# One GpSimd instruction per weight unit in place of several, and a later load of the new values, in a decoder step

**Trace summary.** One profiled execution on the slowest core, in us unless ns is written; L12 is line 12 of the kernel. 1 busy time (PEld: TensorE's weight loads), 2 busy tenths in 40 slices (PEclk: granted clock), 3 DMA queues, 4 the chain that ended last, 5 costly groups with the idle time before them and its releaser, 6 DMA issues.

```text
span 1869.7 us, 29387 instructions
## 1 busy us (share of the span) xinstructions
PE 1699.5 (91%) x12869; PEld 1562.2 (84%) x12873; DVE 734.1 (39%) x1185; ACT 452.6 (24%) x633; POOL 693.5 (37%) x584
## 2 busy tenths in 40 slices
PE   7999999999986999778799977876699999999998
PEld 6999999999846999666587755554699999999998
DVE  6322012333026599476674433320454323012221
ACT  4121111222252234201233323321123211112111
POOL 2443355454202245743054332222144434443432
PEclk9999999999788999887799988877799999999999
DMA  6232333333101223201322266797522322333222
GB/s 166 69 91 63 88 106 107 99 106 124 47 27 61 68 81 91 68 26 42 119 71 76 69 231 260 284 338 267 220 89 70 91 75 67 96 91 82 70 78 83
DMA packets 194529, 203.61 MB, mean 109 GB/s; under 512 B 7249, under 2 KB 180369, under 8 KB 185953
## 3 DMA queue, kind: packets, MB, share of 16 engines
q1 hardware_dynamic: 174064, 105.56, 19.7%
q0 software_dynamic: 12832, 80.29, 12.0%
q10 hardware_dynamic: 7504, 15.88, 2.3%
HBM read 187.21 MB, written 14.30 MB: 108 GB/s over the span
## 4 chain that ended last, share of the span: by engine, by line
PE 83%; DVE 6%; DMA 5%; issue 3%; ACT 2%; POOL 2%; ACTq 0%; SPq 0%; DVEq 0%; POOLq 0%
PE ps L1499 23%; PE ps L1501 22%; PE ps L1500 22%; PE ps L1905 3%; DMA v_page<-in_cache_v,kv_row 3%; DMA k_page<-in_cache_k,kv_row 2%; PE ps L1922 1%; PE ps L1983 1%; PE ps L1856 1%; PE ps L1874 1%; PE ps L1865 1%; PE ps L1790 1%; DVE k_lev L1247 1%; PE ps L1512 1%; PE ps L1629 1%
## 5 line engine op out<-in xcount | busy, mean ns | idle before, releaser
L461 POOL TENSOR_TENSOR w_lo<-raw,w_hi 128x512 fp32r<-128x512 f32 (+1 forms) x398 | 522.0, 1340 | 880.3 <-ACT w_hi L597 880.3
L1499 PE MATMUL ps<-n_lo,w_hi 128*128 128x288 f32 x1824 | 544.4, 298 | 1.1 <-ACT qT L696 1.0
L1500 PE MATMUL ps<-n_hi,w_lo 128*128 128x288 f32 x1824 | 538.8, 295 | 0.0
L1501 PE MATMUL ps<-n_hi,w_hi 128*128 128x288 f32 x1824 | 537.1, 294 | 0.0
L1499 PEld LDWEIGHTS ps<-n_lo,w_hi 128*128 128x128 f32 x1824 | 342.7, 188 | 15.9 <-issue 15.1
L1501 PEld LDWEIGHTS ps<-n_hi,w_hi 128*128 128x128 f32 x1824 | 344.2, 189 | 0.0
L1500 PEld LDWEIGHTS ps<-n_hi,w_lo 128*128 128x128 f32 x1824 | 343.4, 188 | 0.1
L597 ACT ACTIVATE w_hi<-raw 128x2048 fp32r<-128x2048 f32 (+1 forms) x108 | 187.8, 1739 | 269.2 <-PE ps L1501 268.5
L1499 PE MATMUL ps<-hid_lo,w_hi 128*128 128x288 f32 x704 | 208.8, 297 | 0.0
L1500 PE MATMUL ps<-hid_hi,w_lo 128*128 128x288 f32 x704 | 207.7, 295 | 0.0
L1501 PE MATMUL ps<-hid_hi,w_hi 128*128 128x288 f32 x704 | 207.0, 294 | 0.0
(11 more groups left out here) (295 smaller groups left out, 2395.2 us busy)
## 6 DMA issues: line engine op xcount, KB each, us to landing
raw<-in_w_in SPq DMA_DIRECT2D x23, 1024.0 KB, 5.3
raw<-in_ffn_w_gate SPq DMA_DIRECT2D x44, 512.0 KB, 4.0
raw<-in_ffn_w_up SPq DMA_DIRECT2D x44, 512.0 KB, 5.3
raw<-in_ffn_w_down SPq DMA_DIRECT2D x32, 704.0 KB, 4.6
scratch_g<-g_out POOLq DMA_DIRECT2D x8, 576.0 KB, 3.1
gates<-scratch_g ACTq DMA_DIRECT2D x4, 1152.0 KB, 8.8
raw<-in_w_out SPq DMA_DIRECT2D x4, 1024.0 KB, 5.3
scratch_x<-xT ACTq DMA_DIRECT2D x1, 2304.0 KB, 11.9
```

The costliest lines, as they stand in the source:

```text
L461: ins = pool.tensor_tensor(w_lo[:, u % NRAW, part], raw[:, u % NRAW, part], w_hi[:, u % NW, part].bitcast(F32), ALU.subtract)
L1499: pe.matmul(dst, hi, x_lo, start=first, stop=False)
L1500: pe.matmul(dst, lo, x_hi, start=False, stop=False)
L1501: return pe.matmul(dst, hi, x_hi, start=False, stop=last)
```

**Timings so far.**

| what | value |
|---|---|
| median of 3 runs | 1860.99 us (1857.73 to 1871.5) |
| profiled execution, its own time | 1871.5 us |
| profiled execution, span | 1869.7 us |
| mean granted TensorE clock | 0.935 |
| TensorE matmul busy | 1699.5 us (91%) |
| VectorE busy | 734.1 us (39%) |
| ScalarE busy | 452.6 us (24%) |
| GpSimd busy | 693.5 us (37%) |
| chain that ended last: PE / DVE / DMA / POOL | 83% / 6% / 5% / 2% |

**Task.**

```python
def decoder_layer(x, pos, attend, s0, ffn1, mix, ffn2):
    x = x + 0.5 * swiglu(rms_norm(x, ffn1[0]), ffn1[1], ffn1[2], ffn1[3])
    y, k, v, ik, s_new = mixer_block(rms_norm(x, mix[0]), pos, attend, s0, *mix[1:])
    x = x + y
    x = x + 0.5 * swiglu(rms_norm(x, ffn2[0]), ffn2[1], ffn2[2], ffn2[3])
    return x, k, v, ik, s_new

def mixer_block(h, pos, attend, s0, w_in, q_norm, k_norm, lb, o_norm, w_proj_attn, w_proj_hgrn, w_out):
    ...
    (q, k, v, iq, ik, iw, hq, hf, hi, hg, ga, gb) = jnp.split(h @ w_in, IN_OFFSETS, axis=-1)
    ...
    attn = attend(q, k, v, iq, ik, iw, pos).reshape(B, T, WIDTH_A)
    ...
    merged = jax.nn.sigmoid(ga) * (attn @ w_proj_attn) + jax.nn.sigmoid(gb) * (o.reshape(B, T, WIDTH_B) @ w_proj_hgrn)
    return merged @ w_out, k, v, ik, s_new
```

**Change tried.** Three edits. The subtraction that makes `w_lo` becomes one instruction over the unit's whole width, in place of one for every 512 elements. The two multiplications that scale a gate become one, with `rms` read twice through a broadcast view. The DMA that loads `v_new` is issued by ScalarE at the start of sample attention, in place of in the last iteration of prompt attention; between the two places stand the last copies of prompt attention and the `w_hi` copy of the unit after the next.

```diff
@@ lows, on GpSimd
-                    for at in range(0, n, 512):
-                        part = slice(at, min(at + 512, n))
-                        ins = pool.tensor_tensor(w_lo[:, u % NRAW, part], raw[:, u % NRAW, part],
-                                                 w_hi[:, u % NW, part].bitcast(F32), ALU.subtract)
-                    ins.then_inc(S("w_lo_done"), 1)
+                    pool.tensor_tensor(w_lo[:, u % NRAW, :n], raw[:, u % NRAW, :n], w_hi[:, u % NW, :n].bitcast(F32),
+                                       ALU.subtract).then_inc(S("w_lo_done"), 1)
@@ attention_pages, on GpSimd
-                    for a in range(2):
-                        ins = pool.tensor_tensor(part[:, a, :], part[:, a, :], rms[:, :], ALU.mult)
-                    ins.then_inc(S("gate_scaled"), 1)
+                    pool.tensor_tensor(part, part, rms[:, :].unsqueeze(1).to_broadcast([P, 2, T]),
+                                       ALU.mult).then_inc(S("gate_scaled"), 1)
@@ prompt_attention, on ScalarE
-                    if n == 4 * HA - 1:
-                        act.wait_ge(S("pp_dots"), 4 * HA)
-                        act.dma_start(v_new[:, :], out[7][0].rearrange("b q h d -> (b q) (h d)")).then_inc(S("v_new_back"), 16)
@@ sample_attention, on ScalarE
             def sample_attention():
 
+                act.wait_ge(S("pp_dots"), 4 * HA)
+                act.dma_start(v_new[:, :], out[7][0].rearrange("b q h d -> (b q) (h d)")).then_inc(S("v_new_back"), 16)
                 def keys(pair):
```

**Estimate beforehand.** TensorE, busy 91% of the span, was taken to bound the kernel. 1860.99 - 0.7 (handover) + 0 (late load) gave about 1860; with about 1 us lost to stalls, 1861 us, range 1850 to 1873 (8 in 10).

**Outcome.** The kernel now needs 0.81% more time.

The changed kernel takes 1881.12 us (median of 9 runs, 1870.69 to 1886.6). The kernel before, timed beside it, takes 1868.58 us (9 runs, 1857.73 to 1880.76). The ratio is 1.0081, with a 95% interval of 1.0056 to 1.0106: a loss of 15.1 us (10.5 to 19.7, the ratio less one times 1868.58). The two medians alone differ by 12.5 us; the text goes by the ratio, which has an interval.

A forecast was written before the change was run, and what follows sets the result against it.

The forecast's parts named there:

- The merged instructions save GpSimd some 70 us: GpSimd, all units: one w_lo instruction in place of four saves 0.5 to 0.9 us a unit, mostly idle time anyway.
- The later load of the new values: Handover to sample attention: v_new waits for the w_hi copy; TensorE starts 3.5 us later, inside 7.99 us of later waiting.
- the handover gains 0.7 us: Handover to sample attention: w_lo and the last gate's scaling, before the next key page's request, get shorter by 0.7 us together.
- A VectorE instruction caught by a GpSimd instruction: VectorE scaling of prob_p: 0.49 us alone, 1.35 us inside a GpSimd instruction; with 4.5 us instructions, stalls up to three times as long.
- TensorE's slack behind it: Behind stalled VectorE instructions TensorE has a microsecond or more of slack, so about 1 us is lost in all.
- The way to the other side: Some 16 units beside dense VectorE work (token columns, gates) lose 2.5 us each: about 1900 us; slower by over 1%: 0.14.

**Why the prediction was wrong.**

The prediction was no change: 1861 us, 1850 to 1873, with a loss of about 1 us to stalls of VectorE. Measured were 1881.12 us and a loss of 15.1 us (ratio 1.0081, 1.0056 to 1.0106). Some 7.6 us of the distance from 1861 us are the kernel before itself, whose median is 1868.58 us in 9 runs after 1860.99 us in 3; the rest, 12.5 us by the medians, is the change.

The main cause is the w_lo subtraction as one long GpSimd instruction. VectorE casts and subtractions that begin inside it end only after it, and in the output projections TensorE waits for them. With w_lo alone made whole the kernel took 1.0073 times the time of before (1.0037 to 1.0110); with w_lo put back in pieces and the other two edits kept, 0.9992 times (0.9956 to 1.0028). In the output projections, which lost 9.2 of the some 14 us that the profile puts on this cause, holding the still whole instruction back until VectorE was through took the whole 9.2 us away, and the kernel came to 1.0028 times (1.0002 to 1.0053).

- *The merged instructions save GpSimd some 70 us, off the path.* Right: GpSimd's busy time fell by 64.6 us, and none of it shortened a unit of the second FFN (0.0 us over 38 units).
- *The later load of the new values delays TensorE by about 3.5 us, which the wait for the next key page swallows; the handover gains 0.7 us.* Right in kind: TensorE waited 2.60 us for the load, the later wait fell from 7.99 to 4.85 us, and the handover gained 1.0 us. The load left earlier and took longer than forecast: ScalarE issued it 0.60 us before its `w_hi` copy began, not after the copy's end, and it landed after 3.9 us, not 2.7 us.
- *A VectorE instruction caught by a GpSimd instruction ends shortly after that one, and its stall can become three times as long.* Right: in the output projections VectorE casts the merged mixer output to `m_hi` and subtracts the rest into `m_lo`, and the cast went from 1.44 to 4.74 us.
- *TensorE's slack behind it is a microsecond or more, so about 1 us is lost in all.* This is the step that failed: the term of about 1 us measured some 14 us (1.6 at the start, 3.3 in prompt attention, 9.2 in the output projections). The rows that the prediction gave on the stall are from prompt attention only, and it gave none for the slack. In the output projections before, `m_lo` was ready 5.45 us after the end of a unit (1352.18 - 1346.73), and TensorE had 6.31 us of other work (1350.70 - 1344.39, read in the changed kernel): a slack of 0.86 us. The long instruction put `m_lo` at 7.79 us (1352.18 - 1344.39), 2.34 us later, and did so in four units. TensorE stood 1.53 us in each of the first three, which made them 1.8 us longer, and 2.31 us in the fourth, which became 3.8 us longer; some 1.5 us of that is a fall of the granted clock behind the wait.
- *The way to the other side: 16 units beside dense VectorE work lose 2.5 us each, about 1900 us.* The mechanism was the right one, at the wrong stages. The gates lost only one event of 3.3 us, at the selection of keys, and the token columns nothing that can be told from the swings of the clock there. The output projections, which this sentence did not name, lost most.

The trace of before held the warning. Every second cast to `m_hi` in the output projections took 1.44 us and the others 0.46 us, and the long ones began some 0.25 us after GpSimd's w_lo, each time, because the end of one unit releases both. The Trainium skill's "SBUF — State Buffer", section "Who interferes with whom", says that of such a pair the one that issues second blocks for the whole instruction of the first; the 4.74 us of the cast beside the 4.67 us of w_lo agree.

**What to carry to other kernels.**

A GpSimd engine that is idle two thirds of the time can still set the end: ask of each of its instructions which VectorE instruction begins inside it, and whether TensorE waits for that one. Cutting a GpSimd instruction into four pieces cost it some 0.4 us here (4.97 against 4.53 us) and bounded how long VectorE stood (a cast of 1.44 us in place of 4.74 us). That was worth some 15 us, while the time saved on GpSimd shows only in the 1.0 us of the handover to sample attention. Where one event releases both engines, the collision comes every time, and an order between the two removed it without giving up the long instruction: holding w_lo back until `m_lo` was written took away all 9.2 us that the output projections had lost.

**What the runs showed of the hardware.**

- Not every VectorE instruction stands. Of those that began inside a w_lo of the changed kernel with over 1.5 us of it still to run, 31 ended only after it: the casts and copies from SBUF, the tensor_scalar instructions, and the tensor_tensor and scalar_tensor_tensor instructions with two inputs in SBUF. Another 50 ended within it, among them 17 MATCH_REPLACE8 (1.22 us for 1032 elements, as elsewhere), 11 MAX8, and the copies and reductions that read PSUM.
- Part of what pieces seem to cost is VectorE getting in between: four pieces took 5.86 us with the cast and `m_lo` among them, and 4.97 us at the handover, where one whole instruction took 4.53 us. That is 0.15 us for each of the three further pieces, not the 0.3 us that the means of the groups suggest.
- ScalarE issued a DMA that stands behind two compute instructions in its program 0.31 us before the first of them began in the trace (1089.84 against 1090.15 for the gate copy, 1090.44 for the `w_hi` copy); the traces of the two other kernels with the late load show the same (0.31 and 0.32 us).
- The granted clock can fall behind a wait of TensorE, but did not each time: behind a wait of 2.31 us for `m_lo` it was 0.58 in the next 4 us, the lower of the two levels (1.2 GHz) for most of them, and behind the same wait of 2.32 us in the kernel with only w_lo whole it stayed at 1.00.
